# First norm of a hybrid decoder layer: other order of the loads, V per block, keys and queries in shorter spans, two more weight slots

### What is the reference?

```python
h = layer_norm(concat([meta, x]), ln_emb_g, ln_emb_b)
z = h @ w_in + b_in                       # rnn x | rnn gate | q | k | v | attn gate | merge gates
xr, gr, q, k, v, ga, mg = split(z)
y_a = (rg_lru(causal_depthwise_conv(xr)) * silu(gr)) @ w_rnn_out
o   = sliding_window_sink_attention(rope(q), rope(k), v, sinks)
y_b = (o * silu(ga)) @ w_attn_out
mixed = sigmoid(mg[:, :D]) * y_a + sigmoid(mg[:, D:]) * y_b
out = layer_norm(2**0.25 * h + mixed @ w_o + b_o, ln_g, ln_b)[:, 16:]
```

### What does the change do?

The loads of x come ahead of other loads: the constants `cstb` go behind all of x, cosines and sines behind block 5. The load of V's weights waits for block 2, those of the key weights for block 4, of the first query weights for block 6, of the next two for block 8; the last two go to two new slots that share memory with `PT`. Two memsets that served only to order loads are gone. V of block b is made right behind the turning of block b + 1 in the profile's numbering of blocks (the meta block is 0), and waits for all pieces of that same block to have left PSUM. Keys are made in four spans (272, 256, 256, 256), the first query pair in three (512, 256, 256); two spans of keys come after block 4, one of keys and two of queries after block 6. During the norm, the groups rotate over five PSUM banks, not three.

```diff
+    wz += [sb(f"wz{4 + i}", [16, 128], BF16, F0 + 33088 + 4096 * i) for i in range(2)]
...
+    k_spans = [[(0, 272), (272, 256), (528, 256), (784, 256)], [(0, 512), (512, 512)]]
+    q_spans = [[(NMETA, 512), (NMETA + 512, 256), (NMETA + 768, 256)], [(0, 512), (512, 512)]]
...
+        def turned_to(bi):
+            pe.wait_ge(*n.at("piece", bi, 0))
+            pe.wait_ge(*n.at("piece", bi, 3))
...
         def first_norm():
+            kt, q0, q1 = ((0, TK), (0, TK + 1)), ((0, TQ), (0, TQ + 1)), ((0, TQ + 2), (0, TQ + 3))
+            zpool[:] = [0, 1, 2, 6, 7]
             pe.wait_ge(*n.at("in", "cln"))
             for bi in range(9):
-                for g in range(3):
+                for g in range(4):
                     turn_pieces(bi, g)
-                if bi >= 2:
-                    if bi == 2:
-                        pe.wait_ge(*n.at("in", ("wv", 0)))
-                    pe.wait_ge(*n.at("piece", bi - 1, 3))
-                    v_block(0, bi - 2, wv_f)
-                turn_pieces(bi, 3)
-                if bi == 1:
+                if bi == 2:
                     pe.wait_ge(*n.at("in", ("wv", 0)))
                     v_meta(wv_f)
-                if bi in (4, 7):
-                    ci = (bi - 4) // 3
-                    pe.wait_ge(*n.at("piece", bi - 1, 3))
-                    pair_chunk(0, ("k", 0), ci, chunks_m[0][ci], ((0, TK), (0, TK + 1)), ci == 0, False, nothing)
+                    turned_to(1)
+                    v_block(0, 0, wv_f)
+                if bi > 1:
+                    turned_to(bi)
+                    v_block(0, bi - 1, wv_f)
+                if bi == 4:
+                    for ci in range(2):
+                        pair_chunk(0, ("k", 0), ci, k_spans[0][ci], kt, ci == 0, False, nothing)
                 if bi == 6:
-                    pe.wait_ge(*n.at("piece", bi - 1, 3))
-                    pair_chunk(0, ("q", 0, 0, 0), 0, chunks[0][0], ((0, TQ), (0, TQ + 1)), True, False, nothing)
-            pe.wait_ge(*n.at("piece", 8, 3))
-            v_block(0, 7, wv_f)
-            pair_chunk(0, ("k", 0), 2, chunks_m[0][2], ((0, TK), (0, TK + 1)), False, True, nothing)
-            pair_chunk(0, ("q", 0, 0, 0), 1, chunks[0][1], ((0, TQ), (0, TQ + 1)), False, True, nothing)
+                    pair_chunk(0, ("k", 0), 2, k_spans[0][2], kt, False, False, nothing)
+                    for ci in range(2):
+                        pair_chunk(0, ("q", 0, 0, 0), ci, q_spans[0][ci], q0, ci == 0, False, nothing)
+            pair_chunk(0, ("k", 0), 3, k_spans[0][3], kt, False, True, nothing)
+            pair_chunk(0, ("q", 0, 0, 0), 2, q_spans[0][2], q0, False, True, nothing)
+            zpool[:] = [0, 1, 2]
...
# VectorE, first_norm
                 if bi == 4:
                     v.wait_ge(*n.at("in", ("cos", 0)))
                     v.wait_ge(*n.at("in", ("sin", 0)))
-                if bi in (4, 7):
-                    rope(0, ("k", 0), (bi - 4) // 3, chunks_m[0][(bi - 4) // 3], TK)
+                    for ci in range(2):
+                        rope(0, ("k", 0), ci, k_spans[0][ci], TK)
                 if bi == 6:
-                    rope(0, ("q", 0, 0, 0), 0, chunks[0][0], TQ)
-            v_block(0, 7)
-            rope(0, ("k", 0), 2, chunks_m[0][2], TK)
-            rope(0, ("q", 0, 0, 0), 1, chunks[0][1], TQ)
-            v.wait_ge(*n.at("moved", ("k", 0), 2))
+                    rope(0, ("k", 0), 2, k_spans[0][2], TK)
+                    for ci in range(2):
+                        rope(0, ("q", 0, 0, 0), ci, q_spans[0][ci], TQ)
+            rope(0, ("k", 0), 3, k_spans[0][3], TK)
+            rope(0, ("q", 0, 0, 0), 2, q_spans[0][2], TQ)
+            v.wait_ge(*n.at("moved", ("k", 0), 3))
...
# GpSimd, first_norm
-            g.wait_ge(*n.at("in", ("x", 1)))
-            g.memset(wv_f, 0.0).then_inc(*n.up("held_back"))
-            g.wait_ge(*n.own())
+            g.wait_ge(*n.at("in", ("x", 2)))
             g.dma_start(out=wv_f, in_=w_v_d).then_inc(*n.up("wv_in", ("in", ("wv", 0)), by=16))
-            g.wait_ge(*n.at("in", ("x", 3)))
-            g.memset(stg[:, 0, 0:16], 0.0).then_inc(*n.up("held_back", ("held_back",)))
-            for t in (TK, TK + 1, TQ, TQ + 1, TQ + 2, TQ + 3):
+            for bi, t in ((4, TK), (6, TQ)):
+                g.wait_ge(*n.at("in", ("x", bi)))
                 load_in(0, t)
+                load_in(0, t + 1)
+            g.wait_ge(*n.at("in", ("x", 8)))
+            for i in range(2):
+                load_tile((0, TQ + 2 + i), w_in_d[TQ + 2 + i], 4 + i)
...
# SyncE, first_norm
-            load_x(2)
-            load_x(3)
-            s.dma_start(out=cstb[:], in_=cb_d).then_inc(*n.up("cstb_in", ("in", "cstb"), by=16))
-            load_x(4)
+            for bi in range(2, 6):
+                load_x(bi)
             s.dma_start(out=cosT[:], in_=cos_d[:, 0:NMETA + NT]).then_inc(*n.up("cos_in", ("in", ("cos", 0)), by=16))
             s.dma_start(out=sinT[:], in_=sin_d[:, 0:NMETA + NT]).then_inc(*n.up("sin_in", ("in", ("sin", 0)), by=16))
-            for bi in range(5, 9):
+            for bi in range(6, 9):
                 load_x(bi)
-            k_out(0, 0)
-            q_out(0, 0, 0, 0)
-            k_out(0, 1)
-            k_out(0, 2)
-            q_out(0, 0, 0, 1)
+            s.dma_start(out=cstb[:], in_=cb_d).then_inc(*n.up("cstb_in", ("in", "cstb"), by=16))
+            for ci in range(3):
+                k_out(0, ci)
+            for ci in range(2):
+                q_out(0, 0, 0, ci, q_spans[0][ci])
+            k_out(0, 3)
+            q_out(0, 0, 0, 2, q_spans[0][2])
             q_out(0, 0, 1, 0)
             q_out(0, 0, 1, 1)
```

More of the change, by code:

```diff
@@ L35 @@
     "rnn_out", "merged", "norm_consts", "residual_made", "embed_made", "out_summed", "out_stats", "out_normal",
-    "held_back",
     "x0", "x1", "x2", "x3", "cln_in", "sink_in", "cst_in", "cstb_in", "cos_in", "sin_in", "cos_in2", "sin_in2", "wv_in",
-    "w0", "w1", "w2", "w3", "wg0", "wg1", "wo0", "wo1", "wo2", "wo3", "wp0", "wp1", "wp2", "wp3",
+    "w0", "w1", "w2", "w3", "w4", "w5", "wg0", "wg1", "wo0", "wo1", "wo2", "wo3", "wp0", "wp1", "wp2", "wp3",
     "gain_in", "shift_in", "xj0", "xj1", "xs0", "xs1", "hts", "ry0", "ry1", "ry2", "hq0", "hq1", "hq2", "hq3",
@@ L315, in first_norm @@
+                if bi == 6:
+                    pair_chunk(0, ("k", 0), 2, k_spans[0][2], kt, False, False, nothing)
[4 more added lines that the diff above has]
+            zpool[:] = [0, 1, 2]
             for ci in range(2):
-                pair_chunk(0, ("q", 0, 0, 1), ci, chunks[0][ci], ((0, TQ + 2), (0, TQ + 3)), ci == 0, ci == 1, nothing)
+                pair_chunk(0, ("q", 0, 0, 1), ci, chunks[0][ci], q1, ci == 0, ci == 1, nothing)
@@ L378, in attention_item @@
                     for p in range(2):
-                        pe.wait_ge(*n.at("moved", ("q", ps, kh, p), b // 4))
+                        pe.wait_ge(*n.at("moved", ("q", ps, kh, p), 2 if (ps, kh, p, b) == (0, 0, 0, 4) else b // 4))
                 if kh == 0 and b == 0:
-                    pe.wait_ge(*n.at("moved", ("k", ps), len(chunks_m[ps]) - 1))
+                    pe.wait_ge(*n.at("moved", ("k", ps), len(k_spans[ps]) - 1))
                 scores(ps, kh, b, 0)
@@ L924, in first_norm @@
                     v.wait_ge(*n.at("in", "cst"))
-                if bi >= 2:
-                    v_block(0, bi - 2)
+                    v_meta()
+                    v_block(0, 0)
+                if bi > 1:
+                    v_block(0, bi - 1)
                 if bi == 0:
@@ L931, in first_norm @@
                     v.tensor_copy(out=hTm[:, :, 32:48], in_=HT[0][:, :, 0:16]).then_inc(*n.up("hmeta_made", ("hmeta",)))
-                if bi == 1:
-                    v.wait_ge(*n.at("in", "cst"))
-                    v_meta()
                 if bi == 4:
@@ L1278, in pool_program, with load_tile @@
         ring, slots = {"n": 0}, {}
-        def load_tile(tile, src):
-            i = ring["n"] % RING
-            ring["n"] += 1
+        def load_tile(tile, src, slot=None):
+            i = slot
+            if i is None:
+                i = ring["n"] % RING
+                ring["n"] += 1
             if i in slots:
@@ L1295, in load_gates @@
                 g.wait_ge(*n.at("used", ("wg", ps, nb - 2)))
-            elif nb == 0:
-                g.wait_ge(*n.at(*(("stored", ("ht", 7)) if ps == 1 else ("held_back",))))
+            elif ps == 1 and nb == 0:
+                g.wait_ge(*n.at("stored", ("ht", 7)))
             g.dma_start(out=wg[i][:], in_=w_g_d[nb]).then_inc(*n.up(f"wg{i}", ("in", ("wg", ps, nb)), by=16))
         def first_norm():
-            g.wait_ge(*n.at("in", ("x", 1)))
-            g.memset(wv_f, 0.0).then_inc(*n.up("held_back"))
-            g.wait_ge(*n.own())
+            g.wait_ge(*n.at("in", ("x", 2)))
             g.dma_start(out=wv_f, in_=w_v_d).then_inc(*n.up("wv_in", ("in", ("wv", 0)), by=16))
-            g.wait_ge(*n.at("in", ("x", 3)))
```

(16 more changed lines are left out.)

### What did one profiled run look like?

The page is one execution under the profiler, slowest core; times in us unless marked ns, Lnnn a source line. Parts: engine busy times, 40 slices in busy tenths (PEclk is TensorE's granted clock), DMA queues, the critical chain, the costliest instruction groups (busy, mean ns, idle before and its releaser), DMA issues.

```text
span 2426.2 us, 32801 instructions; the slowest of 8 cores (2415.9 to 2426.2 us)
## 1 busy us (share of the span) xinstructions
PE 2315.0 (95%) x11355; PEld 1078.2 (44%) x11560; DVE 1316.7 (54%) x1719; ACT 837.7 (35%) x1352; POOL 169.8 (7%) x318
## 2 busy tenths in 40 slices
PE   4899998999999999999999999989999999999998
PEld 3534434555544444444444444334444444444443
DVE  7555666688845465111684566558886451111167
ACT  3345565666630023110001656656565001100000
POOL 1000000000000000111000000000000000100100
PEclk9999998999999999999999999999999999999999
DMA  8334332344468977666765333324444896654563
GB/s 220 65 68 79 74 70 40 65 72 78 74 156 211 228 169 157 119 108 119 245 201 102 63 71 66 60 44 75 78 79 79 221 229 113 113 96 74 85 220 126
DMA packets 93520, 279.73 MB, mean 115 GB/s; under 512 B 29336, under 2 KB 40344, under 8 KB 80928
## 3 DMA queue, kind: packets, MB, share of 16 engines
q0 software_dynamic: 44928, 160.45, 39.5%
q1 hardware_dynamic: 48144, 116.65, 14.0%
q10 hardware_dynamic: 288, 0.52, 0.1%
HBM read 388.71 MB, written 37.75 MB: 176 GB/s over the span
## 4 chain that ended last, share of the span: by engine, by line
PE 86%; DVE 5%; issue 3%; ACT 2%; DMA 2%; SPq 1%; DVEq 0%; ACTq 0%; POOL 0%; POOLq 0%
PE ps L255 67%; PE ps L521 9%; PE ps L371 4%; DVE s_all L836 3%; PE ps L449 2%; ACT s_all L556 2%; PE ps L341 2%; SPq L1402 1%; DMA s_all<-x 1%; PE ps L347 1%; PE ps L271 1%; DMA s_all<-s_all 1%; DVE s_all L1127 1%; DVE s_all L828 0%; DVE s_all L833 0%
## 5 line engine op out<-in xcount | busy, mean ns | idle before, releaser
L255 PE MATMUL ps<-s_all 128*128 128x512 bf16 (+2 forms) x8424 | 1826.9, 374 | 21.5 <-DVE s_all L836 9.4
L255 PEld LDWEIGHTS ps<-s_all 128*128 128x128 bf16 x8608 | 835.3, 98 | 984.3 <-issue 63.1
L556 ACT ACTIVATE s_all<-ps,s_all 128x512 f32<-128x512 f32 (+4 forms) x540 | 296.5, 606 | 877.8 <-PE ps L255 744.8
L836 DVE SCALAR_TENSOR_TENSOR s_all<-s_all 128x1040 f32<-128x1040 f32 (+4 forms) x312 | 440.1, 1411 | 97.7 <-ACT s_all L556 77.3
L836 DVE SCALAR_TENSOR_TENSOR s_all<-s_all,ps 128x512 f32<-128x512 f32 x128 | 87.6, 687 | 539.6 <-PE ps L255 538.8
L828 DVE TENSOR_TENSOR s_all<-s_all 128x512 bf16<-128x512 f32 (+4 forms) x390 | 260.5, 687 | 199.6 <-ACT s_all L556 172.7
L556 ACT ACTIVATE s_all<-s_all 128x512 f32<-128x512 f32 (+7 forms) x373 | 282.4, 778 | 213.6 <-DVE s_all L1236 159.2
L556 ACT ACTIVATE s_all<-ps 128x512 bf16<-128x512 f32 (+3 forms) x392 | 211.5, 609 | 352.8 <-PE ps L341 298.9
L836 DVE SCALAR_TENSOR_TENSOR s_all<-ps,s_all 128x512 f32<-128x512 f32 (+3 forms) x276 | 191.9, 724 | 89.3 <-DMA s_all<-r_s 35.3
L521 PE MATMUL ps<-s_all 128*128 128x512 bf16 x1004 | 220.3, 379 | 5.0 <-DVE s_all L828 3.9
L1287 POOL DMA_DIRECT2D s_all<-w_in x196 | 104.6, 534 | 1523.8 <-PE ps L255 753.6
(11 more groups left out here) (46 smaller groups left out, 382.0 us busy)
## 6 DMA issues: line engine op xcount, KB each, us to landing
s_all<-w_in POOLq DMA_DIRECT2D x196, 512.0 KB, 6.2
s_all<-x SPq DMA_DIRECT2D x32, 1024.0 KB, 8.3
s_all<-w_attn_out POOLq DMA_DIRECT2D x32, 512.0 KB, 6.3
s_all<-w_rnn_out POOLq DMA_DIRECT2D x32, 512.0 KB, 6.4
r_s<-s_all SPq DMA_DIRECT2D x16, 1024.0 KB, 6.3
s_all<-w_o POOLq DMA_DIRECT2D x32, 512.0 KB, 9.0
s_all<-r_s SPq DMA_DIRECT2D x16, 1024.0 KB, 7.0
out<-s_all SPq DMA_DIRECT2D x15, 1024.0 KB, 4.4
```

The source lines that it names most:

```text
L255: ins = pe.matmul(zb[:, 0:m], lhsT=w[:, kc, :], rhs=src[:, kc, cs:cs + m], start=kc == 0, stop=kc == 15)
L556: return a.activation(out=out, in_=in_, func=func, **kw)
L836: return v.scalar_tensor_tensor(out=out, in0=x, scalar=s, in1=y, op0=op0, op1=op1)
```

### What were the times without the change?

| | before |
|---|---|
| median of 3 runs, us | 2427.05 (2426.09 to 2824.71) |
| profiled execution, us | 2427.79 |
| span of the profiled core, us | 2426.2 (all cores 2415.9 to 2426.2) |
| TensorE busy, share of the span | 95% |
| VectorE, ScalarE, GpSimd busy | 54%, 35%, 7% |
| chain that ended last | TensorE 86%, VectorE 5%, issue 3%, ScalarE 2%, DMA 2%, SyncE's queue 1% |
| TensorE busy in 0-20, 20-40, 40-60, 60-80 us | 1.43, 14.72, 12.14, 17.59 us |
| TensorE busy in 80-100, 100-120, 120-140 us | 16.60, 17.19, 15.57 us |
| TensorE busy in 200-240 us | 39.68 us |
| bytes moved by DMA in 0-20, 20-40, 60-80 us | 235, 220, 15 GB/s |
| first attention matmul | 132.50 us |

### What was predicted before the run?

The first attention matmul, waiting for SyncE's small copies, was taken to bound the change. Block, issue and landing terms summed to attention at 152 us instead of 132.5; a little off for overlap gave 18 us later, 2445 us, range 2431 to 2456.

### Did it help?

New time over old: 1.0089, so slower.

The changed kernel took 2448.16 us (median; its lowest execution 2447.53 us) and the ratio to the kernel before is 1.0089, with an interval of 1.0065 to 1.0113: about 21 us slower. Ratios are used from here on, each against executions of the kernel before on the same chip; they leave out the executions of either kernel that are some per cent longer for reasons outside it (two of four of the kernel before, whose plain median with them is 2451.57 us).

What follows compares the result with a forecast made beforehand.

Steps and rivals of the forecast that it cites:

- one chain up to the first attention matmul: Ahead of attention: x early, then TensorE, ScalarE, VectorE and SyncE's small copies; first attention matmul at 152 us instead of 132.5.
- V in series: In the norm: V waits for its block's pieces, ScalarE 4.29 us plus V 1.91 us; a block costs about 7.4 us.
- third key span landed, VectorE free for block 7: Before block 7: 64 issues take 40 us, issued by about 101 us and landed by about 104 us.
- rest of block 7 with its V: After the third key span's landing: VectorE finishes block 7 and its V is made, 6.5 us.
- block 8 with its V: The last block before the last keys, with its V behind ScalarE: 7.4 us.
- landing, up to the key copy on VectorE: Behind the sixteen issues of the last keys: their copies take 4 us to land.
- landing of the last queries: Behind the last eight issues, just ahead of attention: the copies take 4.5 us to land.
- The wait for x goes and 2 us of it are kept: Early norm: VectorE's 7.63 us wait for x should go; first keys rotated near 61 us, 2 us gained.
- VectorE stands for copies before it takes out block 7: Second query span's rotation waits for the third key span's copies, landed by about 104 us, holding VectorE before block 7.
- 10 us for a fourth key span: SyncE's queue: a fourth key span alone adds 10 us of issues.
- The tail: Last keys to attention: sixteen issues 10 us, landing 4, key copy and query rotation 5, eight issues 5, landing 4.5.
- The way to be not slower: ScalarE and VectorE overlap more, first keys by 52 us, copies never block VectorE, attention near 129 us: 2424 us.

### Why was the prediction right in its chain and wrong in its terms?

The prediction was 2445 us, 18 us slower; measured were 2448 us and a ratio of 1.0089, 21 us slower. It rested on one chain up to the first attention matmul, and that is where the time went: 132.50 us before, 158.66 us after on the profiled cores, 128.7 and 156.4 us on the medians of the eight. The step that failed is the price of V behind ScalarE, put at 1.91 us and measured at up to 3.57 us, and with it the 2 us that the first keys were to gain.

**The main cause.** Two parts of the change each cost over 20 us, against a gain of 9 us from the loads. With the new order of loads, the two weight slots and the five banks alone the kernel took 0.9962 of the kernel before (attention at 124.5 us). With V in series behind ScalarE added it took 1.0047 (148.0 us), with the shorter and earlier spans added instead 1.0051 (149.7 us), with both 1.0089 (158.7 us). The two losses, 23.5 and 25.2 us, overlap: together they make 34.2 us. A slower V partly fills time in which VectorE would stand for copies: with V put back it stood three times, 17 us, in the changed kernel once, 6 us. Read along SyncE's queue of small copies, which attention waits for, the change as a whole is this, on the medians of the cores: the queue issued for 71.2 us instead of 56.8 (112 copies instead of 88), stood empty for 20.7 us instead of 6.8, and started 1.1 us later, and the last copies landed 2.1 us sooner.

**The chain, term by term.** These are the terms of the prediction's sum, and what they measured on the profiled core:

| term, us | forecast | measured |
|---|---|---|
| third key span landed, VectorE free for block 7 | 104 | 105.8 |
| rest of block 7 with its V | 6.5 | 8.5 |
| block 8 with its V | 7.4 | 9.9 |
| last keys and their rotation | 5.7 | 6.6 |
| sixteen issues | 10 | 10.2 |
| landing, up to the key copy on VectorE | 4 | 5.8 |
| key copy and query rotation | 5 | 5.0 |
| eight issues | 5 | 5.0 |
| landing of the last queries | 4.5 | 1.9 |
| first attention matmul | 152 | 158.7 |

The order of the waits is right from end to end; the sum is 6.6 us short, 4.5 of it in the two blocks with their V.

**V in series: right in kind, mis-sized.** The prediction took a V at 1.91 us, the duration of the profile before, where it ran at a granted clock of 1.00. In the changed kernel it took 3.57 us in the last five of the eight blocks of x on the profiled core, at a granted clock of 0.50: the lower of the levels 1.2 and 2.4 GHz. TensorE idles 1.9 to 3.2 us before each V while ScalarE takes out the block. That the clock is a large part of V's cost is shown by filling the gap: with only V in series, 14 matmuls on old data ahead of each wait brought attention from 148.0 to 138.8 us. The Trainium skill's page "TensorE: Matmul & The Clock Gate", section "HAM oscillation — how this bites in real kernels", describes a loop in which TensorE waits for DMA between bursts and starts each burst at the lower clock. The trace shows the same pattern, 3.57 against 1.91 us, behind shorter waits than those of the page's loop, and for ScalarE.

**The wait for x goes and 2 us of it are kept: the wait went, the 2 us failed.** VectorE's wait of 7.63 us became 2.34 us, and yet the first key copies started at 63.01 us, before at 62.77 (on the medians 1.1 us later). V in series, at its real price, ate the gain: with V alone put back the copies started at 59.99 us. That the loads do gain where nothing eats it is shown by the loads alone: the kernel took 9 us less.

**VectorE stands for copies before it takes out block 7: right.** The prediction had the third key span landed at 104 us; VectorE was released at 105.78 us, after 6.04 us, and TensorE behind it after 7.97 us. That this stand, and not the number of copies alone, costs time is shown by moving it: with the second query span behind the last keys and no copy taken away, attention came 8.2 us sooner in the changed kernel and 9.2 us with V put back. One small copy costs SyncE 0.63 us at either width (31 issues in 19.72 us for a span of 348, in 19.59 us for one of 272), so a cut span pays its 16 or 8 issues again: the "10 us for a fourth key span" held, 130.80 to 141.03 us.

**The tail: right, with two misses that cancel in part.** From the last key copies' end to the key copy on VectorE 4 us were forecast and 5.8 measured; the landing of the last queries was forecast at 4.5 us and was 1.9.

**Why the total came close all the same.** In part by luck. The prediction took off 1.5 us from its sum, since waits might overlap more, where 6.6 us were missing; the landing gave 2.6 us that it had not counted; and of the 26 to 28 us at the start of attention only 21 to 23 reached the end of the kernel, which it had no term for.

**The way to be not slower did not happen.** It needed the first keys by 52 us, with V and the turning overlapped. Even with V put back the copies started at 59.99 us, since the sixth block of x arrived only at 44.85 us there; and they blocked VectorE three times all the same.

**What stays open.** How the gain of the loads divides over the order, the memsets, the slots and the banks, and where behind the start of attention about half of it is made; what the 14 us are that V in series costs beside the clock; and how the cost of the spans divides over their widths and their earlier places. With V put back and the second query span moved, 16 us against the loads alone remain. Along SyncE's queue nearly all of them are longer issuing (71.5 us instead of 57.7), but no run took the issues away alone.

### What carries over to other kernels?

Where an in-order engine writes a buffer that small copies drain, count the issues of the queue behind it first: a span cut in two pays its issues twice, and a rotation placed early makes its engine stand for the queue, ahead of work that others wait for. Don't put a short burst of matmuls straight behind the evacuation of its own input; one block of lag keeps TensorE busy, and here it kept its clock too. When you take a duration from a profile for a burst that will now stand behind a wait, look up at which granted clock it ran, and price it at the other level as well. An arrival that is sooner is worth only what the next wait leaves over, so change the loads alone first and measure them. And compare the medians of all cores before you explain a difference of a few microseconds between two profiled ones: here the cores of one execution lay up to 7 us apart.

### What did the runs show of the hardware?

Adding 84 matmuls whose results are thrown away made the kernel with V in series 0.3% faster (1.0047 to 1.0018 of the kernel before), with nothing else changed. The idle gaps that they filled were 1.9 to 3.2 us long, and the work put into each took 1.7 to 2.7 us.

How long the last small copies took to land differed with what else the DMA engines did: 3.1 to 4.8 us after the last issue on the cores of the kernel before, where the engines of the profiled core were busy for 0.78 of that time, and 1.6 to 2.6 us in the changed kernel (0.13). No run changed that load alone.

Normalising the 16 rows of the meta block took VectorE 4.64 us in the kernel before, while GpSimd cleared 128 x 4096 elements (3.51 us, from 9.07 us on). Without that memset the same instruction took 1.33 us. Timeline rows, of the kernel before and of the kernel after:

```profile
9.02 4.64 DVE L833 TENSOR_SCALAR s_all<-s_all 16x2048 f32<-16x2048 f32 x1
9.07 3.51 POOL L1302 MEMSET s_all<- 128x4096 bf16 x1 [8.38 <-DMA s_all<-x]
```

```profile
9.36 1.33 DVE L840 TENSOR_SCALAR s_all<-s_all 16x2048 f32<-16x2048 f32 x1
```

No run here took the memset away alone. The Trainium skill's page "SBUF — State Buffer", section "Who interferes with whom", says that VectorE and GpSimd share a pair of ports as an exclusive lock, and that `tensor_scalar` can enter the modes that take it. The 3.3 us more, close to the memset's own 3.51, agree; which of the two had the ports first can't be told from their starts, 9.02 and 9.07 us.
